# A layer with RWKV-7 and stick-breaking heads: the recurrence's matrices as 64x64 diagonal blocks, products in two 64x64 tiles of the matrix engine

## The edit

N, B, A, K, the inverse and its factors shrink from 128x128 to 64 columns on 128 partitions: the two diagonal 64x64 blocks, one above the other. Every product of such matrices becomes two, one with rows and output partitions 0 to 63, one with 64 to 127 (`chunk_rows`). All four Gram products are made at once, in other columns of the banks. The output's products with ark and arb come in every chunk instead of every second one. The masks are loaded as their diagonal blocks, with two more small buffers, the gate has a buffer of its own, and PE's loop over the pairs is written out. ACT, DVE and POOL work on half the columns in the masks and the levels. Cut to its core:

```diff
-                m_r = sb("m_r", [P, 9, P], F32, cr)
+                m_c = sb("m_c", [P, 9, CH], F32, cr)
+                ones_r = sb("ones_r", [P, P], F32, cr)
+                id_c = sb("id_c", [P, CH], F32, cr)
...
-                u_i = sb("u_i", [P, 2, 4, P], F32, cr)
-                t_i = sb("t_i", [P, 2, 4, P], F32, cr)
+                u_i = sb("u_i", [P, 2, 4, CH], F32, cr)
+                t_i = sb("t_i", [P, 2, 4, CH], F32, cr)
...
-                gate_r = [nb[:, m].rearrange("p u t -> p (u t)") for m in range(2)]
+                gate = sb("gate", [P, 2, HALF], F32, cr)
+                gate_r = [gate[:, m] for m in range(2)]
...
-            pool.dma_start(m_r[:, :, :], mask_d[:, :].rearrange("p (m t) -> p m t", t=P)).then_inc(s_mld, 16)
+            masks = mask_d[:, :].rearrange("p (m t) -> p m t", t=P)
+            for pp in range(2):
+                half = slice(CH * pp, CH * pp + CH)
+                pool.dma_start(m_c[half], masks[half, :, half]).then_inc(s_mld, 16)
+            pool.dma_start(ones_r[:, :], masks[:, M_ONES]).then_inc(s_mld, 16)
             pool.memset(zero_r[:, :], 0.0).then_inc(s_zr, 1)
             pool.memset(st[:, :, :], 0.0).then_inc(s_zr, 1)
+            pool.wait_ge(s_mld, 48)
+            pool.tensor_tensor(id_c[:, :], m_c[:, M_FULL], m_c[:, M_STRICT], ALU.subtract).then_inc(s_zr, 1)
...
                     def gram(g, m, lhs, rhs):
-                        for u, tl, e in units:
-                            h_ = slice(e * HD, e * HD + HD)
-                            a = m % 2 * 2 * P + tl * P
-                            mm = pe.matmul(banks[4 + 2 * g + e][:, a:a + P], lhs[h_, cols(g, tl)], rhs[h_, cols(g, tl)],
-                                           start=True, stop=True)
+                        for tl in range(2):
+                            for pp, tr in enumerate(chunk_rows):
+                                a = (2 * g + tl) * P + pp * CH
+                                for e in range(2):
+                                    h_ = slice(e * HD, e * HD + HD)
+                                    mm = pe.matmul(banks[4 + 2 * g + e][tr, m * P + tl * CH:m * P + (tl + 1) * CH],
+                                                   lhs[h_, a:a + CH], rhs[h_, a:a + CH], start=True, stop=True)
                         step(mm)
...
-                        for m, rhs in enumerate((t[0], R)):
-                            gram(g, m, t[4], rhs)
+                        for m, (lhs, rhs) in enumerate(((t[4], t[0]), (t[4], R), (K, t[0]), (K, R))):
+                            gram(g, m, lhs, rhs)
                     fill("gram1")
-                    for m, (lhs, rhs) in enumerate(((K, t[0]), (K, R))):
-                        for g in range(2):
-                            quad("dve", f"B.{g}")
-                            gram(g, m, lhs, rhs)
...
                             for u, _, _ in units:
-                                mm = pe.matmul(banks[4 + 2 * g][:, u * CH:(u + 1) * CH], nb[:, g, u], half_blocks(t_i[:, g, u], l, 0),
-                                               start=True, stop=True)
+                                for tr in chunk_rows:
+                                    mm = pe.matmul(banks[4 + 2 * g][tr, u * CH // 2:(u + 1) * CH // 2], nb[tr, g, u],
+                                                   half_blocks(t_i[tr, g, u], l, 0), start=True, stop=True)
                             step(mm)
...
-                        if pp == 0:
-                            for e in range(2):
-                                pe.matmul(yt[e * HD:(e + 1) * HD, tl * P:(tl + 1) * P], t2_tok[g][:, 1, tl, e * HD:(e + 1) * HD],
-                                          ark[:, g, tl + 2 * e], start=True, stop=False, skip_group_check=True)
+                        for e in range(2):
+                            pe.matmul(yt[e * HD:(e + 1) * HD, tl2:tl2 + CH], t2_tok[g][tr, 1, tl, e * HD:(e + 1) * HD],
+                                      ark[tr, g, tl + 2 * e], start=True, stop=False, skip_group_check=True)
...
-                        if pp == 1:
-                            for e in range(2):
-                                mm = pe.matmul(yt[e * HD:(e + 1) * HD, tl * P:(tl + 1) * P], sa[:, c // 2, e * HD:(e + 1) * HD],
-                                               arb[:, g, tl + 2 * e], start=False, stop=True, skip_group_check=True)
+                        for e in range(2):
+                            mm = pe.matmul(yt[e * HD:(e + 1) * HD, tl2:tl2 + CH], sa[tr, c // 2, e * HD:(e + 1) * HD],
+                                           arb[tr, g, tl + 2 * e], start=False, stop=True, skip_group_check=True)
...
-            with pe.Fori(0, NPAIR - 1) as i:
-                rw_pe(i, RW0 + 4 * i)
-            rw_pe(NPAIR - 1, None)
+            for i in range(NPAIR):
+                rw_pe(i, RW0 + 4 * i if i < NPAIR - 1 else None)
```

More of the change, by code:

```diff
@@ L124, in layer_kernel @@
                 tt = sb("tt", [P, 6, HALF], F32, cr)
-                n_t = [ld[:, 1 + g, 0:HALF].rearrange("p (u t) -> p u t", t=P) for g in range(2)]
-                nb = sb("nb", [P, 2, 4, P], F32, cr)
-                arb = sb("arb", [P, 2, 4, P], F32, cr)
-                ark = sb("ark", [P, 2, 4, P], F32, cr)
-                z_t = sb("z_t", [P, 2, 4, P], F32, cr)
+                n_t = [ld[:, 1 + g, 0:4 * CH].rearrange("p (u t) -> p u t", t=CH) for g in range(2)]
+                nb = sb("nb", [P, 2, 4, CH], F32, cr)
+                arb = sb("arb", [P, 2, 4, CH], F32, cr)
+                ark = sb("ark", [P, 2, 4, CH], F32, cr)
+                z_t = sb("z_t", [P, 2, 4, CH], F32, cr)
                 aak = z_t
-                u_i = sb("u_i", [P, 2, 4, P], F32, cr)
-                t_i = sb("t_i", [P, 2, 4, P], F32, cr)
+                u_i = sb("u_i", [P, 2, 4, CH], F32, cr)
+                t_i = sb("t_i", [P, 2, 4, CH], F32, cr)
                 sa = sb("sa", [P, 4, P], F32, cr)
@@ L851, in rw_act @@
                             goq(half_blocks(flat(z_t[:, g]), l, 0),
-                                banks[4 + 2 * g][:, 0:HALF // 2].rearrange("p (c t) -> p c t", t=2 << l), ACT.Copy)
+                                banks[4 + 2 * g][:, 0:2 * CH].rearrange("p (c t) -> p c t", t=2 << l), ACT.Copy)
                         due(f"z{l}")
@@ L879, in rw_act @@
                         quad("pe", f"y.{g}")
-                        goq(yb[:, g * 2 * P:(g + 1) * 2 * P], banks[5 + 2 * g][:, 0:2 * P], ACT.Copy)
+                        goq(yb.rearrange("p (c b t) -> p b c t", b=2, t=CH)[:, g],
+                            banks[5 + 2 * g][:, 0:4 * CH].rearrange("p (c t) -> p c t", t=CH), ACT.Copy)
                     due("m")
@@ L1230, in rw_dve @@
                     due("post")
-            dve.wait_ge(s_mld, 16)
-            dve.wait_ge(s_zr, 2)
+            dve.wait_ge(s_mld, 48)
+            dve.wait_ge(s_zr, 3)
             with dve.Fori(0, NPAIR - 1) as i:
@@ L1434, in rw_pe @@
                     units = [(u, u % 2, u // 2) for u in range(4)]
+                    chunk_rows = [slice(CH * pp, CH * pp + CH) for pp in range(2)]
                     def cols(g, tl):
@@ L1475, in rw_pe @@
                         for u, tl, e in units:
-                            mm = pe.matmul(banks[4 + 2 * g][:, by_unit(g, tl, e)], aak[:, g, u], t2_tok[g][:, 1, tl, e * HD:(e + 1) * HD],
-                                           start=True, stop=True)
+                            for tr in chunk_rows:
+                                mm = pe.matmul(banks[4 + 2 * g][tr, by_unit(g, tl, e)], aak[tr, g, u],
+                                               t2_tok[g][tr, 1, tl, e * HD:(e + 1) * HD], start=True, stop=True)
                         step(mm)
@@ L1492, in rw_pe @@
                             for u, _, _ in units:
-                                mm = pe.matmul(banks[5 + 2 * g][:, u * CH:(u + 1) * CH], z_t[:, g, u], half_blocks(u_i[:, g, u], l, 1),
-                                               start=True, stop=True)
+                                for tr in chunk_rows:
+                                    mm = pe.matmul(banks[5 + 2 * g][tr, u * CH // 2:(u + 1) * CH // 2], z_t[tr, g, u],
+                                                   half_blocks(u_i[tr, g, u], l, 1), start=True, stop=True)
                             step(mm)
@@ L1504, in rw_pe @@
                         for u, tl, e in units:
-                            mm = pe.matmul(banks[4 + 2 * g][:, by_unit(g, tl, e)], u_i[:, g, u], x_t[g][:, tl, e * HD:(e + 1) * HD],
-                                           start=True, stop=True)
+                            for tr in chunk_rows:
+                                mm = pe.matmul(banks[4 + 3 * g][tr, by_unit(g, tl, e)], u_i[tr, g, u],
+                                               x_t[g][tr, tl, e * HD:(e + 1) * HD], start=True, stop=True)
                         step(mm)
@@ L1513, in rw_pe @@
                         tr = slice(CH * pp, CH * pp + CH)
-                        yt = banks[5 + 2 * g]
```

(7 more changed lines are left out.)

58 lines of the change are left out of this document (29 added, 29 removed).

## The program it belongs to

```python
def step(state, inp):
    r_t, w_t, k_t, v_t, kk_t, a_t = inp
    sa = jnp.einsum('bhvk,bhk->bhv', state, kk_t)
    state = (state * w_t[:, :, None, :]
             - sa[..., None] * (a_t * kk_t)[:, :, None, :]
             + v_t[..., None] * k_t[:, :, None, :])
    y_t = jnp.einsum('bhvk,bhk->bhv', state, r_t)
    return state, y_t
```

## Where the time went without the edit

| | |
|---|---|
| median of 3 runs | 4027.18 us (4020.99 to 4037.97) |
| the profiled execution: span | 4052.5 us |
| PE, PEld busy | 3707.0, 2939.6 us |
| DVE, ACT, POOL busy | 1952.6, 1470.6, 389.8 us |
| mean granted PE clock | 0.920 |
| recurrence, first PE product to last store | 1380.6 to 3205.4 us |

### Its profile

One profiled execution on the slowest core, in us unless ns is written; L12 is line 12 of the kernel. 1 busy time (PEld: TensorE's weight loads), 2 busy tenths in 40 slices (PEclk: granted clock), 3 DMA queues, 4 the chain that ended last, 5 costly groups with the idle time before them and its releaser, 6 DMA issues.

```text
span 4052.5 us, 52239 instructions
## 1 busy us (share of the span) xinstructions
PE 3707.0 (91%) x18161; PEld 2939.6 (73%) x18161; DVE 1952.6 (48%) x3416; ACT 1470.6 (36%) x2784; POOL 389.8 (10%) x491
## 2 busy tenths in 40 slices
PE   6999999999999799998989998999977898989997
PEld 5777777777777577777767777777755686878786
DVE  3264564565565544444545444455544325442444
ACT  4164464465455332222222222222222224333433
POOL 2000000000000011111111111111111000010001
PEclk9999999999999998898989988899975699999999
DMA  3212212212212211011111111111000233343322
GB/s 123 89 40 73 67 36 72 67 39 72 67 36 74 63 42 38 31 43 45 32 45 45 43 34 41 34 43 45 30 22 10 91 127 115 104 141 115 125 94 83
DMA packets 217289, 257.27 MB, mean 63 GB/s; under 512 B 12061, under 2 KB 146302, under 8 KB 214782
## 3 DMA queue, kind: packets, MB, share of 16 engines
q1 hardware_dynamic: 200878, 199.84, 15.4%
q0 software_dynamic: 16208, 54.68, 3.9%
HBM read 203.03 MB, written 51.45 MB: 63 GB/s over the span
## 4 chain that ended last, share of the span: by engine, by line
PE 78%; DVE 10%; issue 6%; ACT 4%; DMA 2%; DVEq 0%; POOL 0%; ACTq 0%; SPq 0%; POOLq 0%
PE ps L422 31%; PE ps L1563 17%; PE ps L1486 4%; PE ps L1493 4%; PE ps L1364 3%; PE ps L1390 3%; PE ps L1375 3%; ACT tt L775 2%; PE ps L1525 2%; PE ps L1519 1%; PE ps L1517 1%; PE ps L1526 1%; PE ps L1444 1%; PE ps L1505 1%; PE ps L1464 1%
## 5 line engine op out<-in xcount | busy, mean ns | idle before, releaser
L422 PE MATMUL ps<-xh,wh 128*128 128x512 f32 x2080 | 736.8, 437 | 32.9 <-DVE wl L400 32.9
L422 PE MATMUL ps<-xl,wh 128*128 128x512 f32 x2080 | 681.2, 410 | 0.0
L422 PE MATMUL ps<-xh,wl 128*128 128x512 f32 x2080 | 673.9, 406 | 0.0
L422 PEld LDWEIGHTS ps<-xh,wh 128*128 128x128 f32 x2080 | 384.6, 199 | 159.8 <-issue 66.7
L422 PEld LDWEIGHTS ps<-xl,wh 128*128 128x128 f32 x2080 | 414.7, 199 | 95.7
L422 PEld LDWEIGHTS ps<-xh,wl 128*128 128x128 f32 x2080 | 412.9, 199 | 95.5
L396 ACT ACTIVATE wh<-w_raw 128x512 fp32r<-128x512 f32 x260 | 162.1, 629 | 715.3 <-PE ps L422 711.1
L1244 DVE TENSOR_TENSOR vl<-v_raw,vh 128x1024 fp32r<-128x1024 f32 x136 | 166.6, 1225 | 434.3 <-ACT vh L900 434.1
L400 DVE TENSOR_TENSOR wl<-w_raw,wh 128x512 fp32r<-128x512 f32 x260 | 178.1, 690 | 387.0 <-ACT wh L396 374.1
L900 ACT ACTIVATE vh<-v_raw 128x1024 fp32r<-128x1024 f32 x136 | 144.2, 1060 | 467.1 <-PE ps L1563 466.7
L623 POOL TENSOR_TENSOR nb<-ld,m_r 128x512 f32<-128x512 f32 x160 | 217.2, 1370 | 831.5 <-DVE ld L1162 479.4
(11 more groups left out here) (237 smaller groups left out, 5436.2 us busy)
## 6 DMA issues: line engine op xcount, KB each, us to landing
w_raw<-in_w_in SPq DMA_DIRECT2D x260, 256.0 KB, 2.9
u_t<-u_stage SPq DMA_DIRECT2D x130, 256.0 KB, 2.1
v_raw<-in_w_out SPq DMA_DIRECT2D x64, 512.0 KB, 3.8
v_raw<-in_w_plg SPq DMA_DIRECT2D x64, 512.0 KB, 3.8
x_in<-in_x SPq DMA_DIRECT2D x8, 1024.0 KB, 10.8
m_in<-mix_t SPq DMA_DIRECT2D x16, 512.0 KB, 3.9
x_res<-in_x SPq DMA_DIRECT2D x8, 1024.0 KB, 4.9
layer_out<-rows POOLq DMA_DIRECT2D x32, 256.0 KB, 3.0
```

Of the source, the lines that this page charges most:

```text
L422: mm = pe.matmul(banks[2 * par + t][:, :], wt[:, q % 2, k % QK], xt[:, k, t * HALF:(t + 1) * HALF], start=(k == 0 and n == 0), stop=(k == ...
```

## Forecast, written ahead of the run

It took the matrix engine (PE) and its granted clock to bound the kernel; -22 us over 14 half-steps, -36 in the last two and +4 at the start made -54, so 3973 us, range 3840 to 4060.

## On the chip

Run time went down by 4.2%.

The changed kernel takes 3871.34 us (median of 5 runs, 3836.85 to 3970.84); the kernel before, on the same chip, 4025.49 us. The ratio is 0.9582, 95% interval 0.954 to 0.9624: faster, by 154 us in the medians against 54 forecast, inside the range. The runs are not alike: their mean granted clocks are 0.921, 0.912, 0.910, 0.898 and 0.881 from the shortest to the longest. The profiled execution is the longest, at 0.881. Runs over 1.5% above the fastest of their kernel are left out of the ratios, which flatters a kernel that spreads by itself: by the medians of all runs this one stands at 0.9617, its repeat (first experiment) at 0.9661 and the eleventh run at 0.9663. The repeat's profile stands beside this one.

What follows compares the result with a forecast made beforehand.

Steps and rivals of the forecast that it cites:

- masks: Products and masks up to the first transpose: 14.4 to 8.5 us a half-step, bounds 7.5 and 10.
- transposes to first level: Between transposes and first level: -0.5 us a half-step, smaller aak product (-0.9) but a wait for ACT's copy.
- levels: Five levels of the inverse: 26.2 to 23.6 us a half-step; 15.6 at full clock, 24.5 at half, nine in ten at half.
- chunks: Eight chunks: 27.6 to 35 us a half-step; added products +2.1 at full clock, +2.8 at half, the clock mostly falling.
- The product of a level: In the levels, one group's 16 instructions overlap on two quarters: 0.45 us instead of 0.90 at full clock, 0.85 at half.
- Rival 3: Levels' products: quarters writing one bank take turns, so no overlap; about +265 us, 4290 us; chance 0.09.
- the chain that I sketched: One group's level at full clock: product, ACT copy, product, DVE and transpose, hand-overs, 2.4 us; POOL as releaser would refute it.
- Rival 1: Levels and chunks: the clock holds as it did before; -213 us in all, 3814 us; chance 0.15.
- rival 2: The clock holds in the chunks and falls in the levels, or the reverse: -140 us, 3887 us; chance 0.15.
- rival 4: The slow clock spreads over the whole half-step, +2 to +8 us in each: about 4060 us; chance 0.07.
- The levels' products fill two quarters: Reason given for 1.2 GHz from the first levels through chunk 1: quarter-array products, 32 moving columns at a time, with pauses.
- The last two half-steps: Half-steps without projection tiles, at half clock before and after: -22 us for the last, -14 for the one before.

Runs made afterwards that it cites:

- first experiment: The changed kernel timed again, nothing edited: 3895.91 us (3846.28 to 3972.28, 6 runs), ratio 0.959 to the kernel before.
- eleventh run: Changed kernel plus eleven idle 64x64 products a half-step, in levels and chunks, of 64 columns instead of 256: 3907.48 us, ratio 0.959, on another chip.
- first profile: Profile of the changed kernel's longest run in its first timing, mean granted clock 0.881; that timing's median was 3871.34 us.
- second profile: Profile of the unedited changed kernel from its repeat timing: a run of 3863.16 us, clock 0.912.
- fifteenth run: Changed kernel plus seven idle 64x64 products of 256 columns a half-step, in the levels alone: 3828.53 us, ratio 0.9494, the fastest.
- fourth run: Changed kernel with the chunks back in their old form (ark and arb 128x128, zero-padded, serving two chunks): 3837.97 us, ratio 0.9523.
- fifth: Changed kernel plus eleven idle 64x64 products of 256 columns a half-step, in levels and chunks: 3840.23 us, ratio 0.9528.
- sixth run: Changed kernel, no idle products, with four projection tiles moved from ahead of the masks into the levels: 3883.47 us, ratio 0.9622.

## Review

### Why the prediction was right or wrong

| step, us a half-step | before | forecast | first profile | second profile |
|---|---|---|---|---|
| masks | 14.4 | 8.5 | 7.6 | 7.6 |
| transposes to first level | 5.15 | 4.65 | 4.6 | 4.6 |
| levels | 26.2 | 23.6 | 23.5 | 19.2 |
| products behind | 3.65 | 2.85 | 3.2 | 2.55 |
| chunks | 27.6 | 35 | 33.15 | 31.3 |
| what follows | 7.2 | 8.0 | 7.95 | 7.3 |
| ahead of the masks | 29.8 | 29.8 | 31.5 | 31.0 |
| half-step | 114.1 | 112.5 | 111.5 | 103.5 |

**Masks, transposes: right.** All Gram products at once, no wait for B, DVE's halved operations at 0.39 to 0.43 us as costed. 7.6 is near my lower bound of 7.5.

**The product of a level: right in kind, a little short in size.** Quarters overlap in one bank: 0.52 us a phase against 0.45 forecast, 0.87 at half against 0.85. Rival 3 wanted 0.90 at full clock and is refuted, and with it, for this pattern, the rule of the Trainium skill (TensorEngine Tiling (Array Packing), "Gotcha 1: PSUM Pressure"): two row tiles that write one bank in different output partitions did not take turns. The levels are 16.7 us at full clock where I had 15.6, 24.0 to 25.6 where half of them and more is at 1.2 GHz, where I had 24.5. In the full-clock stage above, PE's waits of 1.1 us were ended by DVE and ACT, as in the chain that I sketched, and not by POOL.

**The chunks: the cost is there, a third smaller at full clock.** The chunks of half-step 1 of the kernel before, a stretch that the forecast had not used:

```profile
1567.34:1592.72 25.38, 24.60 (x126) 16.43 (x126) 8.18 (x26) 3.17 (x6) 0.00 (x0) 0.93 0.00 1
```

The fifteenth run's, shown above, take 26.75 us at nearly the same grant: +1.4 us, forecast +2.1. And those of the last half-step in the second profile, at half clock:

```profile
2972.16:3000.63 28.47, 27.99 (x128) 18.86 (x128) 8.17 (x26) 3.03 (x6) 0.00 (x0) 0.50 0.00 1
```

Against 25.79 that is +2.7, forecast +2.8. The fourth run shows that undoing this part pays.

**How often the grant falls: wrong, and this is the step that failed.** I had "nine in ten at half" in the levels and 35 us for the chunks, "most of chunks 3 to 7" at 1.2 GHz. Against the second profile, which is near the median, the forecast is 137 us too long, and 62 of them are in the levels (23.6 against 19.2 us) and 52 in the chunks (35 against 31.3). The share of the levels at half clock was 0.70 in the first profile (231 of 329 us) and 0.31 in the second (83 of 269); of the chunks 0.57 and 0.44. Before it was about a quarter of each. I took one pattern for all half-steps and all executions, where the changed kernel stands at an edge: the same instructions come out full in one half-step and half in the next. Between the two profiles 95.6 us hang on it, nearly the whole difference between forecast and median. That levels (23.6 and 23.5 us) and half-step (112.5 and 111.5) agree with the first profile is luck: it is the longest of five runs, and in its levels too small a price at full clock stands against too large a share at half. Rival 1 (3814) put the levels' clock where the idle products of the fifteenth run hold it; the median lies near rival 2's 3887, and by its mechanism only in part: both stages lose the clock, in some half-steps. Part of rival 4 came too: the stretches ahead of the masks and behind the chunks, forecast at +0.8 us together, took 2.4 us more in the first profile and 1.2 in the second (at half 4.2 us before, 9.8 and 6.7 after).

**My reason for it was wrong too.** "The levels' products fill two quarters" would have made quarter products useless; the fifth and fifteenth runs held the clock with them. The other half of that sentence, "with 32 moving columns at a time", no run tests by itself, since the idle products that held the clock had 256. "PE pauses in every level" is no better alone: the sixth run held it with 17.1 us of pauses, and the rows that I read it from show PE idle for 0.37 us in either stage, the one at 1.00 and the one at 0.77. What the runs bear out is narrower: in the levels, adding work to TensorE, by wide products, narrow ones of 256 columns or tiles, brings the grant back, and the short ones of the eleventh run did not. In the chunks wide products took the half clock from 10.1 us (none there, fifteenth run) to 7.5 and cost what they gave (30.5 against 29.9 us); narrow ones did not lower it. The measure behind both is open.

**The last two half-steps:** forecast -14 and -22; 105.7 to 88.3 and 121.7 to 93.3 in the first profile, -17.4 and -28.4. The levels fell to 16.5 us instead of 19.1, since the grant was 0.69 there and not 0.50.

**The loop written out,** counted at nothing: 22 us slower in the kernel before, with a lower clock. In the changed kernel the pair of runs with empty instructions shows no clear difference, so how much of it the change carries is open.

**The start:** la's load is issued 4.89 us behind the mask load (1361.79 to 1366.68) instead of 1.05, as forecast; POOL came to the mask load 4.8 us earlier in this execution, so the first product is not later.

**The sum** was made against a profiled execution of 4052.5 us. Between the two profiled executions the difference is 83 us, of which 14 x 2.6 = 36 in the half-steps with tiles and 46 in the last two, against 54 forecast. The other 71 us between the medians come in because the first profile stands 98 us above the median of its kernel and the profile before 27 above; the second profile, 8 us under the median, has the shorter time in the stages that lose the clock.

### What to carry to other kernels

When a change makes TensorE's instructions smaller, cost the instruction at both granted clocks first, and then give the share of time at either a wide range of its own; here instruction costs came out within about 1 us a stage and the clock moved the levels by up to nine, 16.7 to 25.6 us. Look whether runs of one kernel spread with the mean grant: then a profile shows one draw, and a second profile is worth more than a closer look at the first. Such a spread can be bought off: seven useless 64x64 products in a half-step cost 1.3 us and gave back more, while the same products in the chunks only cost.

### What the runs showed of the hardware that I had not expected

- One kernel's time over 3.5% (3836.85 to 3972.28 us in 11 runs) in step with a mean grant of 0.921 to 0.880, where the kernel before, timed more often, stays within 1.4% (4008.48 to 4062.59).
- 64x64 instructions on the two diagonal quarters, with output in one bank and different partitions, start in pairs 6 to 7 ns apart, a pair every 58 ns (32 instructions in 1.04 us); the Gram products, on all four quarters, start one every 15 ns (16 from 1623.95 to 1624.19).
- In the levels of this kernel a useless product on a quarter of the array held the full clock as one on all of it did (no half clock in 14 stages of either run), for 0.18 us instead of 0.44.
- 25 empty instructions a half-step, some 0.06 us each in a level stage at full clock, made a kernel of 3870 to 3900 us one of 3961 us, with stands of up to 4.0 us that no wait explains.
- A loop written out cost 22 us of 4034 without one instruction of work more (4056.03 us, mean grants of 0.914 to 0.922).
